# Bias rows mirrored in memory, plain transposes of queries and heads, and another VectorE order in heads 0 and 1

**Trace summary.** One profiled execution on the slowest core, in us unless ns is written; L12 is line 12 of the kernel. 1 busy time (PEld: TensorE's weight loads), 2 busy tenths in 40 slices (PEclk: granted clock), 3 DMA queues, 4 the chain that ended last, 5 costly groups with the idle time before them and its releaser, 6 DMA issues.

```text
span 513.9 us, 7248 instructions; the slowest of 8 cores (507.0 to 513.9 us)
## 1 busy us (share of the span) xinstructions
PE 488.8 (95%) x2810; PEld 424.1 (83%) x2810; DVE 364.1 (71%) x457; ACT 282.1 (55%) x407; POOL 86.7 (17%) x65
## 2 busy tenths in 40 slices
PE   0999997999999999999999999999999999999994
PEld 0879886799988998889989998789788878888883
DVE  2669897684267535673069999989786589987992
ACT  3560553241333113652255798676777479998671
POOL 0303524043140611431024100000100000000110
PEclk9999999799999999999999999999999999999998
DMA  7985609341165513374049999999999799999961
GB/s 209 299 257 139 145 16 245 92 154 42 44 202 139 189 43 68 138 207 162 1 107 319 271 305 304 286 319 297 346 264 332 215 336 317 296 317 293 316 246 41
DMA packets 64340, 106.88 MB, mean 208 GB/s; under 512 B 3337, under 2 KB 25226, under 8 KB 64050
## 3 DMA queue, kind: packets, MB, share of 16 engines
q1 hardware_dynamic: 62866, 103.98, 67.0%
q10 hardware_dynamic: 1440, 2.45, 1.3%
HBM read 103.75 MB, written 2.66 MB: 207 GB/s over the span
## 4 chain that ended last, share of the span: by engine, by line
PE 71%; DVE 13%; issue 6%; DMA 5%; ACT 3%; POOL 1%; SPq 0%; POOLq 0%; DVEq 0%; ACTq 0%
PE bank L912 19%; PE bank L914 18%; PE bank L913 18%; DVE w_lo L1701 8%; PE transpose_banks L937 3%; DMA w_raw<-in_w_cq 3%; DMA x_t<-in_x_keys_t 3%; PE bank L998 2%; PE score_banks L912 1%; PE score_banks L982 1%; PE score_banks L914 1%; PE score_banks L913 1%; PE score_banks L983 1%; PE transpose_banks L913 1%; PE transpose_banks L912 1%
## 5 line engine op out<-in xcount | busy, mean ns | idle before, releaser
L1701 DVE TENSOR_TENSOR w_lo<-w_raw,w_hi 128x1024 fp32r<-128x1024 f32 x168 | 205.6, 1267 | 3.5 <-ACT w_hi L1338 2.2
L1338 ACT ACTIVATE w_hi<-w_raw 128x1024 fp32r<-128x1024 f32 x128 | 128.7, 1053 | 20.6 <-DMA w_raw<-in_w_ff 6.3
L912 PE MATMUL bank<-w_hi,x_t_hi 128*128 128x256 f32 (+1 forms) x256 | 76.9, 300 | 0.0
L914 PE MATMUL bank<-w_hi,x_t_lo 128*128 128x256 f32 (+1 forms) x256 | 75.9, 296 | 0.0
L913 PE MATMUL bank<-w_lo,x_t_hi 128*128 128x256 f32 (+1 forms) x256 | 75.8, 296 | 0.0
L912 PE MATMUL bank<-x_t_hi,w_hi 128*128 128x512 f32 x128 | 53.1, 415 | 16.1 <-DVE x_t_lo L1757 12.9
L834 POOL TENSOR_SCALAR w_hi<-w_raw 128x1024 fp32r<-128x1024 f32 x36 | 46.0, 1285 | 115.6 <-PE bank L914 95.6
L1833 DVE CUSTOM_DVE_ANT_0 scores<-score_banks,bias_tile 128x1024 f32<-128x1024 f32 x16 | 19.6, 1224 | 53.1 <-PE score_banks L983 52.6
L914 PE MATMUL bank<-x_t_hi,w_lo 128*128 128x512 f32 x128 | 51.8, 405 | 0.0
L913 PE MATMUL bank<-x_t_lo,w_hi 128*128 128x512 f32 x128 | 51.8, 405 | 0.0
L912 PEld LDWEIGHTS bank<-w_hi,x_t_hi 128*128 128x128 f32 x256 | 49.1, 192 | 1.5 <-DVE w_lo L1872 0.2
(11 more groups left out here) (225 smaller groups left out, 982.1 us busy)
## 6 DMA issues: line engine op xcount, KB each, us to landing
w_raw<-in_w_ff SPq DMA_DIRECT2D x64, 512.0 KB, 12.2
w_raw<-in_w_in SPq DMA_DIRECT2D x31, 512.0 KB, 9.4
w_raw<-in_w_gate SPq DMA_DIRECT2D x16, 512.0 KB, 9.0
w_raw<-in_w_ckv SPq DMA_DIRECT2D x16, 512.0 KB, 12.4
x_t<-in_x_keys_t SPq DMA_DIRECT2D x8, 512.0 KB, 13.8
bias_tile<-row_scratch SPq DMA_DIRECT2D x8, 512.0 KB, 5.5
w_raw<-in_w_b_proj SPq DMA_DIRECT2D x8, 512.0 KB, 12.4
w_raw<-in_w_a_proj SPq DMA_DIRECT2D x8, 512.0 KB, 14.6
```

The costliest lines, as they stand in the source:

```text
L912: mm(acc, ah, bh, start=start, stop=False)
L914: return mm(acc, al, bh, start=False, stop=stop)
L1338: A(WH[slot][:], WR[RAW[high][0]][:], ACT.Copy).then_inc(w_hi_act, 1)
L1701: V.tensor_tensor(WL[slot][:], WR[RAW[split][0]][:], WH[slot][:].bitcast(F32), ALU.subtract).then_inc(w_lo, 1)
```

**Timings so far.**

| | before |
|---|---|
| time, median of 3 runs | 513.21 us (513.05 to 513.59) |
| the profiled execution's own time | 515.71 us |
| span of its slowest core | 513.9 us (cores: 507.0 to 513.9) |
| PE busy | 488.8 us (95%) |
| DVE busy | 364.1 us (71%) |
| ACT busy | 282.1 us (55%) |
| POOL busy | 86.7 us (17%) |
| PE in the chain that ended last | 71% |

**Reference program.**

```python
xn = rmsnorm(h, norm_mix_g)
proj = xn @ w_in                      # pool channels u, then q, k, v (8 heads, two maps of 64)
y_a = multiscale_pool(u, w_pool_group, pool_scale) @ w_a_proj
for blk in range(S // 128):           # one block per core
    s = einsum('bqhmd,bkhmd->bhmqk', q, k) * scale
    bias = rel_bias[t5_bucket(kp[None, :] - qp[:, None])].T      # depends on key - query alone
    s = where(kp // 64 <= qp // 64, s + bias, NEG_INF)
    p = softmax(s)
    a = p[:, :, 0] - lam * p[:, :, 1]
    o = einsum('bhqk,bkhe->bqhe', a, v)
y_b = (rmsnorm(o, subln_g) * (1 - lambda_init)) @ w_b_proj
h = h + (g_a * y_a + g_b * y_b) @ w_out      # sigmoid gates g from xn
h = h + cross_attention(rmsnorm(h), rmsnorm(mem))
h = h + square(relu(rmsnorm(h) @ w_ff1)) @ w_ff2
return rmsnorm(h, final_norm_g)
```

**Patch.** Bias rows are written to memory back to front, loaded from element 1 on, and read backwards by VectorE's `bias_scores`; GpSimd reads the mask backwards. Partition p then belongs to query p, so queries and heads go through plain transposes; the merged rows are still flipped. TensorE's wait for the mirrored identity moves to them. On VectorE, `k_scale(1, 0)` goes ahead of `combine(0)`, the scaling of own_t (`XR`) goes from the end of head 0 to a place ahead of `combine(1)`, and one more unit is split ahead of head 0's output.

```diff
@@ sync: load_bias
-                src = row_scratch[h:h + 1, 0:1]
+                src = row_scratch[h:h + 1, 1:2]
@@ gpsimd
-                nc.gpsimd.tensor_tensor(BT[:], BT[:], MASK[:], ALU.add).then_inc(bias_ready, 1)
+                nc.gpsimd.tensor_tensor(BT[:], BT[:], MASK[:, ::-1], ALU.add).then_inc(bias_ready, 1)
-            nc.gpsimd.memset(MASK[P // 2:P, S - DH:S], NEG * DH ** 0.5).then_inc(mask_set, 1)
+            nc.gpsimd.memset(MASK[0:P // 2, S - DH:S], NEG * DH ** 0.5).then_inc(mask_set, 1)
@@ tensor
-                flipped(("q heads", i), QN[:], i)
+                columns(("q heads", i), QN[:], i)
-            pe.wait_ge(flip_loaded, 16)
             q_heads(0)
-                flipped(("heads", i), O[:].rearrange("p h e -> p (h e)"), i)
+                columns(("heads", i), O[:].rearrange("p h e -> p (h e)"), i)
             ck_job(2, hi=1)
+            pe.wait_ge(flip_loaded, 16)
             merged_transposes(0)
@@ vector: bias_scores
-                signal_free(V.tensor_tensor_reduce(out=PM[:, m, :], in0=SC[:, :], in1=BT[:], scale=-(DH ** -0.5),
+                signal_free(V.tensor_tensor_reduce(out=PM[:, m, :], in0=SC[:, :], in1=BT[:, ::-1], scale=-(DH ** -0.5),
@@ vector: bias rows
-                signal_free(V.tensor_scalar(BR[:, i * BCUT:(i + 1) * BCUT], bank_of("bias rows", i)[0:HEADS, 0:BCUT],
+                signal_free(V.tensor_scalar(BR[:, BL - (i + 1) * BCUT:BL - i * BCUT], bank_of("bias rows", i)[0:HEADS, 0:BCUT][:, ::-1],
@@ vector: the loop over heads
                 bias_scores(h, 1)
+                if h == 0:
+                    k_scale(1, 0, ahead=0)
+                if h == 1:
+                    dve.wait_ge(own_t, 1)
+                    V.tensor_tensor(XR[:], XR[:], XRSTD[:, S - XW:S].unsqueeze(1).broadcast_to([P, KT, XW]),
+                                    ALU.mult).then_inc(own_t, 1)
                 combine(h)
-                k_scale(h + 1, 0)
+                if h:
+                    k_scale(h + 1, 0)
...
                 if h == 0:
-                    split_for("attend", 0, ahead=0)
-                    dve.wait_ge(own_t, 1)
-                    V.tensor_tensor(XR[:], XR[:], XRSTD[:, S - XW:S].unsqueeze(1).broadcast_to([P, KT, XW]),
-                                    ALU.mult).then_inc(own_t, 1)
+                    split_for("attend", 0, ahead=1)
                 head_out(h, ahead=None if h else 0)
```

**Forecast.** TensorE was taken to set the pace, nearly full except where it waits for VectorE. From 513.2 us, 6.0 us gained and 0.6 us given back made 507.8 us, range 505.8 to 511.0.

**Effect.** The kernel now needs 1.0% less time.

The changed kernel takes 508.02 us (median of 4 runs, 507.79 to 508.14) against 513.21 us: ratio 0.9895, 95% interval [0.9883, 0.9907], so 5.2 us or 1.05% faster. The profiled execution took 507.79 us; its cores' spans are 506.0, 503.8, 504.1, 505.4, 505.0, 504.0, 505.5 and 504.0 us. The late cores gained more than the early ones: the spread over the cores fell from 6.9 to 2.2 us.

What follows compares the result with a forecast made beforehand.

Steps and rivals of the forecast that it cites:

- the cause: End of head 0: own_t's scaling delays head 2's key-weight split; the new VectorE order ends it near 87.5, not 90.2.
- The wait and the clock: TensorE before head 2's key matmuls: the 2.90 us wait all but goes, and without it no clock fall is expected.
- The clock's term: Core 0, 90.4 to 95.8: 5.4 us of TensorE work at clock 0.50 should then take 2.7 us.
- The early key scaling: Key scaling moved into VectorE's gap before combine(0): brings the head-1 scores forward by about 0.4 us more.
- What is given back: Own_t's scaling ahead of combine(1): up to 2.2 us against 0.9 us slack, 0.2 us filled; about 0.6 us new wait.
- The plain transposes are no gain: Transposes on TensorE: 8 instructions in 1.03 us against 1.05 us for the flips, 0.1 us over four jobs.
- The rival: VectorE reads mirrored bias at half speed, 1.2 us more per 16 instructions; 10 us come back, 518 us; slower 0.10.
- The predicted net: Whole change: 6.0 us gained from wait, clock and key scaling, less 0.6 us of new wait before combine(1).

**Why the prediction was right, and the steps of it that were wrong.**

It said 507.8 us, and 508.02 us was measured. The direction and the cause were right; that the number is this close is in part luck, as errors of both signs stand in its terms.

**The main cause is VectorE's order at the end of head 0.** In the kernel before, VectorE scaled own_t (2.17 us on core 0) ahead of the split of head 2's key weights, which TensorE needed next and for which it stood 2.90 us. With VectorE's new order alone, and bias, mask and transposes as before, the kernel took 508.86 us, a ratio of 0.9903 against 0.9895 for the whole change. Swapping just these two neighbours in the changed kernel, with the split ahead of own_t's scaling or behind it, moved the ratio from 0.9901 to 0.9952.

**The wait and the clock were separate terms, as predicted.** The prediction had 2.9 us from TensorE's wait and 2.7 us from the half-speed matmuls behind it, on the ground that the granted clock fell because TensorE stood still. Filling that wait in the kernel before with 2.7 us of useless matmuls, and leaving all else as it was, kept the granted clock of that stretch at 1.00 on all cores and took 0.30% or 1.5 us off the kernel (ratio 0.9970, interval [0.9955, 0.9984]), although the filling outlasts the shorter waits of the early cores. The page "TensorE: Matmul & The Clock Gate" of the Trainium skill, in the section "What's actually happening", has it that "the default state is throttled, and activity releases the throttle"; this run agrees, 0.50 with the wait and 1.00 with the wait filled.

**The clock's term holds for the worst core only.** In the kernel before, the way from head 1's first bias instruction to head 2's took 45.2 us on core 0, 44.2 us on cores 2, 4 and 6, whose clock rose again earlier (core 4 had 0.50 from 90 to 93 us and 0.95 from 93 to 96 us), and 42.6 us on the four cores without a fall. So the fall cost 2.7 us on core 0, as predicted, and 1.6 us on the other three. Core 0's terms were taken off the median of 513.2 us, but its execution was one of 515.7 us.

**The early key scaling was mis-sized.** It was given 0.4 us, TensorE's wait for the keys. Putting it back behind combine(0) in the changed kernel lengthened the stage by 0.8 us on the mean of the cores, since the split then ends later too: a wait of 0.61 us for it came back on the slowest core. In the changed kernel the keys are ready 1.1 us before TensorE's scores start, and the split runs in that time.

**What is given back agreed by luck.** The prediction had 0.6 us of new wait ahead of head 1's transposes, and the trace after has 0.58 us on core 0. But its own numbers do not give that: 2.2 us of work less 0.9 us of slack and 0.2 us filled are 1.1 us, and with the 1.35 us that own_t's scaling took at its new place they are 0.2 us. What made up the rest was not foreseen: on cores 0, 3, 4 and 6 the split ahead of own_t's scaling took 1.80, 1.98, 1.57 and 1.56 us beside a GpSimd instruction, and TensorE waited 0.58, 0.76, 0.35 and 0.35 us; on the other four the split took 1.22 us and there was no wait. With own_t's scaling behind the early split instead, its cost falls on head 1's second scores (0.38 us on core 0), and the stage from head 0's to head 2's bias instruction is 57.2 us either way.

**The step that failed: "The plain transposes are no gain".** The prediction took a group of 8 plain transposes in 1.03 us and a group of 8 flip instructions in 1.05 us as the same work and expected 0.1 us over four jobs. But the 8 plain ones were eight tiles, two jobs, and the 8 flips four tiles, one job. A plain transpose is one TensorE instruction for a tile, a product with the mirrored identity is two. The span from the first turn to the next matmul fell from 0.81 to 0.36 us for four tiles, 1.8 us of TensorE's time over the four jobs, and the profile counts 16 matmuls fewer. With mirroring alone and VectorE's old order the kernel took 512.89 us, ratio 0.9977 [0.9964, 0.9989], 1.2 us against 0.1 us predicted. Half of the saved work, 0.9 us where the heads are turned, came to nothing: the wait for a weight split in that stretch grew from 0.43 to 1.09 us and the next matmuls started at the same distance as before. Of the queries' two jobs, 0.45 us each, the first brought head 0's bias instruction only 0.16 us nearer (8.75 us behind the turn, 8.91 us before); the second lies where TensorE sets the pace, and with the new order in both kernels the stage takes 57.9 us without the plain transposes and 57.2 us with them. That makes 0.6 to 0.8 us; the rest of the 1.2 us is within the interval and not settled.

**The rival was wrong.** The strongest case for a slower kernel had VectorE read the mirrored bias at half speed. The bias instruction has a mean of 1224 ns before and after, and GpSimd's mask addition, which reads the mask backwards, a median of 2396 ns before and 2394 ns after.

On core 0 the parts add up so: 2.90 us of wait, 0.42 us of wait for the keys, 2.7 us by the clock and 0.45 us at one turn of the queries, less 0.58 us, makes 5.9 us; its stage from head 0 to head 2 shortened from 63.86 to 57.54 us, by 6.3 us; the 0.4 us between them are not accounted for. The predicted net was 5.4 us. The measured time fell by 5.2 us, as the slowest core of an execution does not always have the whole wait and the whole fall. So two errors partly cancel: the gain on core 0 was put too low, by the transposes and the key scaling, and core 0's gain was taken for that of the median execution (between the two profiled executions the time fell by 7.9 us, between the medians by 5.2 us).

**What to carry to other kernels.**

Where an engine works in program order, look at what stands directly ahead of the instruction that the pacing engine waits for; work that nobody needs yet goes behind it, and a move of one place can be worth more than the work's own duration, because a stall of TensorE can be followed by matmuls at half clock (here, 5.4 us of them behind a stall of 2.90 us). Before you compare two groups of rows, divide each by the tiles it turns, not by the instructions it counts. A saving on TensorE counts only where TensorE sets the pace: the same transposes saved time at the queries and none at the heads.

**What the runs showed of the hardware.**

A stall shorter than I had thought lowered the clock on some cores and not on others: in the kernel before, core 0 stood 2.90 us and fell to 0.50, core 2 stood 2.16 us and had 0.54 from 90 to 93 us, but core 3 stood 2.09 us and kept 1.00, and core 5 kept it after 1.56 us. In the kernel with mirroring alone and VectorE's old order, core 1 stood just 1.56 us and had 0.79 and 0.65 in the two stretches of 3 us around and behind it, while core 5 stood 1.56 us too and kept 1.00. So the length of the stall alone does not decide it; what else does is not shown here. In the kernel before, the cores that fell had spans of 511.3 to 513.9 us and those that did not 507.0 to 509.8 us, a good part of the spread of 6.9 us.

own_t's scaling, one instruction with two operands in SBUF, took 1.34 to 1.36 us where GpSimd was idle or started after it, and 1.40 to 2.24 us where GpSimd was in the middle of an instruction, by how much of that was left; the split took 1.22 us and up to 2.1 us likewise. In the changed kernel's trace of core 0:

```profile
89.47 1.06 POOL L834 TENSOR_SCALAR w_hi<-w_raw 128x1024 fp32r<-128x1024 f32 x1 [3.20 <-DMA w_raw<-in_w_in]
...
89.80 1.80 DVE L1701 TENSOR_TENSOR w_lo<-w_raw,w_hi 128x1024 fp32r<-128x1024 f32 x1
```

VectorE's split starts 0.33 us after GpSimd's instruction and takes 0.58 us longer than its 1.22 us. "SBUF — State Buffer" of the Trainium skill, in "Who interferes with whom", states that a VectorE instruction with two SBUF inputs contends with a GpSimd instruction that reads SBUF; these rows agree. So part of the wait of 2.90 us was probably GpSimd's: on core 0 before, own_t's scaling and the split took 3.91 us together, 1.33 us more than the 2.58 us of core 5, and core 0 waited 1.34 us longer than core 5's 1.56 us. No run took GpSimd's work away, so this share is argued from the rows and not shown by an experiment.
